# Second attention of a two-block transformer kernel: from sixteen steps to eight, with hand-written engine orders

### Which function is being tuned?

```python
def one_chunk(args):                 # chunked_relbias_attention, chunks of 64
    ...
    sc = jnp.einsum('bihd,bjhd->bhij', q_blk, kb).astype(jnp.float32) * scale
    sc = sc + bias[None]
    ...
    p = jax.nn.softmax(sc, axis=-1).astype(vb.dtype)
    return jnp.einsum('bhij,bjhd->bihd', p, vb)

def one_block(args):                 # block_causal_attention, 128 queries
    q_blk, i = args
    q_chunk = (i * Q_BLOCK + jnp.arange(Q_BLOCK)) // CHUNK
    sc = jnp.einsum('bqhd,bkhd->bhqk', q_blk, k).astype(jnp.float32) * scale
    mask = k_chunk[None, :] <= q_chunk[:, None]
    sc = jnp.where(mask[None, None], sc, NEG_INF)
    p = jax.nn.softmax(sc, axis=-1).astype(v.dtype)
    return jnp.einsum('bhqk,bkhd->bqhd', p, v)
```

### Which lines change?

The sixteen steps become eight, each of one pair of heads and both query tiles. The first head's scores of both tiles go into one bank and the second's into the other. For pairs 0 to 3 TensorE makes all four score matmuls in one call that alternates heads; for pairs 4 to 7 one call makes a head's two. The value products of both tiles are one call. Half of the copies that take the turned q and k out of PSUM go from ScalarE to VectorE, and one weight split of VectorE moves to a later place. The output projection of chunk 6 is one piece instead of two. Instead of a loop with a fixed lag, each engine's calls are listed one by one.

```diff
-        OUT_SPLIT = [(3, 5), (4, 7), (5, 9), (6, 11), (7, 13)]
-
-        def step(n):
-
-            pair, i = divmod(n, 2)
-            return pair, i, i + 1, sc[n % 3][:, 0:2 * P * (i + 1)].rearrange("p (h k) -> p h k", h=2)
+
+        def scores(p, i):
+
+            u = sc[p % 2] if i else sc[2][:, 256 - p % 2 * 256:512 - p % 2 * 256]
+            return u[:, 0:2 * P * (i + 1)].rearrange("p (h k) -> p h k", h=2)
+
+        def keyed(p, i):
+
+            return PT1[p % 2 if i else 2 + p % 2][:, 0:2 * P * (i + 1)]
 
...
+            def exps(p, i, hh):
+                j, u = 4 * p + 2 * (1 - i) + hh, scores(p, i)[:, hh, :]
+                e.wait_ge(s_add, j + 1)
+                e.activation(u, u, ACT.Exp, bias=sm[:, j:j + 1], scale=-1.0, accum_out=sr[:, j:j + 1]).then_inc(s_exp, 1)
+
+            def copied(m, i):
+                w = 2 * P * (i + 1)
+                e.wait_ge(s_tr, 2 * m + 2 - i)
+                if m >= 2:
+                    e.wait_ge(s_pv, m - 1)
+                e.activation(keyed(m, i), ps[TURN][:, 0:w], ACT.Copy).then_inc(s_pt, 1)
+
+            def high(m):
+                e.wait_ge(s_pv, m + 1)
+                e.activation(Hh[:, m, :], ps[OUT][:, m % 2 * L:(m % 2 + 1) * L], ACT.Copy).then_inc(s_hdh, 1)
 
...
+            exps(0, 1, 0)
+            exps(0, 1, 1)
+            heads_turned(0)
+            values(0)
+            exps(0, 0, 0)
+            exps(0, 0, 1)
+            exps(1, 1, 0)
+            copied(0, 1)
+            exps(1, 1, 1)
+            exps(1, 0, 0)
+            copied(0, 0)
+            exps(1, 0, 1)
+            exps(2, 1, 0)
+            exps(2, 1, 1)
+            values(1)
+            copied(1, 1)
+            exps(2, 0, 0)
+            exps(2, 0, 1)
+            heads_turned(2)
+            copied(1, 0)
...
+            exps(7, 1, 0)
+            copied(5, 0)
+            high(4)
+            copied(6, 1)
+            exps(7, 1, 1)
+            exps(7, 0, 0)
+            copied(6, 0)
+            split(CH["w_out2", 7])
+            high(5)
+            exps(7, 0, 1)
+            copied(7, 1)
+            high(6)
+            copied(7, 0)
+            high(7)
+            load_table(ACT.Silu)
...
+            def normed_rows(p, i):
+                j, u = 4 * p + 2 * (1 - i), scores(p, i)
+                r = sri[:, j:j + 2]
+                e.wait_ge(s_exp, j + 2)
+                e.reciprocal(r, sr[:, j:j + 2]).then_inc(s_rcp, 1)
+                e.wait_ge(s_rcp, 2 * p + 2 - i)
+                e.tensor_tensor(u, u, r.unsqueeze(2).broadcast_to([P, 2, u.shape[2]]), ALU.mult).then_inc(s_nrm, 1)
+
+            def biased(p, i, hh):
+                w, u, j = P * (i + 1), scores(p, i), 4 * p + 2 * (1 - i) + hh
+                if p == 0:
+                    e.wait_ge(s_bA, 16)
+                if p == 1 and i == 0:
+                    e.wait_ge(s_qr, 8)
+                if p >= 2:
+                    e.wait_ge(s_tr, 2 * (p - 2) + 2 - i)
+                e.wait_ge((s_sc0, s_sc)[hh], p + 1)
+                e.tensor_tensor_reduce(out=u[:, hh, :], in0=ps[SB[hh]][:, (1 - i) * 2 * P:(1 - i) * 2 * P + w],
+                                       in1=bias2(2 * p + hh, i, w), scale=-1.0 if p < 4 else -float(96 ** -0.5),
+                                       scalar=3e38, op0=ALU.add, op1=ALU.min, accum_out=sm[:, j:j + 1]).then_inc(s_add, 1)
+
+            def low(m):
+                e.wait_ge(s_hdh, m + 1)
+                e.tensor_tensor(Hl[:, m, :], ps[OUT][:, m % 2 * L:(m % 2 + 1) * L], Hh[:, m, :],
+                                ALU.subtract).then_inc(s_hdl, 1)
 
...
+            def heads_turned(m):
+
+                dst, g = ((kTb, "g_bk"), (qTb, "g_bq"))[m // 4]
+                i, n = divmod(m % 4, 2)
+                e.wait_ge(s_thP, m + 1)
+                e.tensor_scalar(dst[0:96, 4 * n:4 * n + 4, i * P:(i + 1) * P],
+                                ps[FB[i][n]][0:96, :].rearrange("p (h q) -> p h q", h=4),
+                                cols[0:96, COLS[g][0]:COLS[g][0] + 1], None, ALU.mult).then_inc(s_thD, 1)
+
+            k_scaled(0)
+            biased(0, 1, 0)
+            biased(0, 1, 1)
+            k_scaled(1)
+            biased(0, 0, 0)
+            biased(0, 0, 1)
+            k_scaled(2)
+            normed_rows(0, 1)
+            biased(1, 1, 0)
+            biased(1, 1, 1)
+            biased(1, 0, 0)
+            biased(1, 0, 1)
+            normed_rows(0, 0)
+            k_scaled(3)
+            biased(2, 1, 0)
+            biased(2, 1, 1)
+            normed_rows(1, 1)
+            biased(2, 0, 0)
+            biased(2, 0, 1)
+            heads_turned(1)
+            normed_rows(1, 0)
...
+            heads_turned(5)
+            heads_turned(7)
+            biased(4, 1, 0)
+            normed_rows(3, 1)
+            biased(4, 1, 1)
+            split(CH["w_out2", 2])
+            biased(4, 0, 0)
+            biased(4, 0, 1)
...
-            def attention(fill):
-
-
-                def score(n, hh):
-                    pair, i, blocks, _ = step(n)
-                    w = P * blocks
-                    o = ps[SB[n % 2]][:, hh * w:(hh + 1) * w]
-                    if pair < 4:
+            def scored(p, hh):
+
+                w = [P, 2 * P]
+                o = [ps[SB[hh]][:, (1 - i) * 2 * P:(1 - i) * 2 * P + w[i]] for i in range(2)]
+                for i in (1, 0):
+                    if p < 4:
                         r = slice(64 * hh, 64 * hh + 64)
-                        return e.matmul(o, qTa[r, pair, i * P:(i + 1) * P], kTa[r, pair, 0:w], start=True, stop=True)
-                    hd = 2 * pair + hh - 8
-                    return e.matmul(o, qTb[0:96, hd, i * P:(i + 1) * P], kTb[0:96, hd, 0:w], start=True, stop=True)
-
-                for n in range(STEPS + 3):
-                    if n == 0:
-                        e.wait_ge(s_qkTa, 4)
-                    if n == 8:
-                        e.wait_ge(s_thA, 8)
-                    if n < STEPS:
-                        if n >= 2:
-                            e.wait_ge(s_add, 2 * n - 2)
-                        score(n, 0).then_inc(s_sc0, 1)
-                    if n == 0:
-                        value_row(3, 0)
-                    m = n - 2
-                    if 0 <= m < STEPS:
-                        _, _, blocks, u = step(m)
-                        e.wait_ge(s_nrm, m + 1)
-                        if m:
-                            e.wait_ge(s_pt, m)
-                        else:
-                            e.wait_ge(s_va, 2)
-                        for c in range(blocks):
-                            for hh in range(2):
-                                mm = e.transpose(ps[TURN][:, (2 * c + hh) * P:(2 * c + hh + 1) * P],
-                                                 u[:, hh, c * P:(c + 1) * P], ident)
-                        mm.then_inc(s_tr, 1)
-                    if n < STEPS:
-                        e.wait_ge(s_sc0, n + 1)
-                        score(n, 1).then_inc(s_sc, 1)
-                    if n == 0:
-                        value_row(3, 1).then_inc(s_used, 1)
-                    m = n - 3
-                    if 0 <= m < STEPS:
-                        pair, _, blocks, _ = step(m)
-                        e.wait_ge(s_pt, m + 1)
-                        if m == 8:
-                            e.wait_ge(s_vb, 4)
-                        if m >= 2 and m % 2 == 0:
-                            e.wait_ge(s_hdl, m // 2)
-                        for c in range(blocks):
-                            for hh in range(2):
-                                hd = (2 * pair + hh) % 8
-                                mm = e.matmul(ps[OUT][64 * hh:64 * hh + 64, m % 4 * P:(m % 4 + 1) * P],
-                                              (Va if pair < 4 else Vb)[:, c, 64 * hd:64 * hd + 64],
-                                              PT1[m % 4][:, (2 * c + hh) * P:(2 * c + hh + 1) * P], start=(c == 0),
-                                              stop=(c == blocks - 1))
-                        mm.then_inc(s_pv, 1)
-                    fill(n)
+                        yield e.matmul(o[i], qTa[r, p, i * P:(i + 1) * P], kTa[r, p, 0:w[i]], start=True, stop=True)
+                    else:
+                        hd = 2 * p + hh - 8
+                        yield e.matmul(o[i], qTb[0:96, hd, i * P:(i + 1) * P], kTb[0:96, hd, 0:w[i]], start=True, stop=True)
+
+            def scored_both(p):
+
+                if p:
+                    e.wait_ge(s_add, 4 * p)
+                a, b = scored(p, 0), scored(p, 1)
+                next(a)
+                next(b)
+                next(a).then_inc(s_sc0, 1)
+                next(b).then_inc(s_sc, 1)
+
+            def scored_one(p, hh):
+                e.wait_ge(s_add, 4 * p - 1 + hh)
+                _, m = scored(p, hh)
+                m.then_inc((s_sc0, s_sc)[hh], 1)
+
+            def probs_turned(m, i):
+                u = scores(m, i)
+                e.wait_ge(s_nrm, 2 * m + 2 - i)
```

(288 more changed lines are left out.)

14 lines of the change are left out of this document (removed).

### What did one profiled run look like?

The page is one execution under the profiler, slowest core; times in us unless marked ns, Lnnn a source line. Parts: engine busy times, 40 slices in busy tenths (PEclk is TensorE's granted clock), DMA queues, the critical chain, the costliest instruction groups (busy, mean ns, idle before and its releaser), DMA issues.

```text
span 826.1 us, 12099 instructions
## 1 busy us (share of the span) xinstructions
PE 805.8 (98%) x4426; PEld 665.6 (81%) x4426; DVE 555.8 (67%) x971; ACT 468.2 (57%) x885; POOL 45.3 (5%) x63
## 2 busy tenths in 40 slices
PE   5999999899999999999999999999999999999996
PEld 2798767688888888788888888887677888888885
DVE  2389675778777676677666665597676676666652
ACT  4582576665445554566555554675776665555542
POOL 1010000100000000100000000059000000000000
PEclk9999999999999999999999999999999999999999
DMA  9997871349877655077666655184123386666501
GB/s 359 409 391 267 354 282 58 122 155 364 280 260 226 222 180 173 26 256 253 205 205 203 204 166 167 49 349 157 52 77 129 127 280 208 204 201 206 175 1 52
DMA packets 45243, 166.28 MB, mean 201 GB/s; under 512 B 4992, under 2 KB 5120, under 8 KB 44928
## 3 DMA queue, kind: packets, MB, share of 16 engines
q1 hardware_dynamic: 44896, 164.98, 58.5%
q10 hardware_dynamic: 288, 0.52, 0.2%
HBM read 164.43 MB, written 1.05 MB: 200 GB/s over the span
## 4 chain that ended last, share of the span: by engine, by line
PE 77%; ACT 2%; issue 1%; DVE 1%; POOL 0%; POOLq 0%; ACTq 0%; DVEq 0%
PE ps L1502 24%; PE ps L1504 13%; PE ps L1529 12%; PE ps L1531 11%; PE ps L1533 11%; PE ps L1729 1%; PE ps L1773 1%; PE ps L1812 1%; PE ps L1754 1%; ACT PT L538 1%; PE ps L1978 0%; PE ps L1731 0%; PE ps L1522 0%; PE ps L1524 0%; PE ps L1523 0%
## 5 line engine op out<-in xcount | busy, mean ns | idle before, releaser
L979 DVE TENSOR_TENSOR lo<-raw,hi 128x1024 fp32r<-128x1024 f32 (+2 forms) x247 | 293.7, 1217 | 98.3 <-ACT hi L526 98.2
L1502 PE MATMUL ps<-T,hi 128*128 128x512 f32 x864 | 303.7, 392 | 0.0
L526 ACT ACTIVATE hi<-raw 128x1024 fp32r<-128x1024 f32 (+2 forms) x247 | 249.6, 1044 | 15.4 <-DMA raw<-in_w_in_v 6.8
L1504 PE MATMUL ps<-T,lo 128*128 128x256 f32 x864 | 243.5, 282 | 0.0
L1502 PEld LDWEIGHTS ps<-T,hi 128*128 128x128 f32 x864 | 162.2, 188 | 35.1
L1529 PE MATMUL ps<-hi,T 128*128 128x512 f32 (+2 forms) x500 | 169.4, 396 | 0.4 <-DVE T L1218 0.4
L1531 PE MATMUL ps<-lo,T 128*128 128x512 f32 (+2 forms) x500 | 165.7, 389 | 0.0
L1533 PE MATMUL ps<-hi,T 128*128 128x512 f32 (+2 forms) x500 | 165.5, 389 | 0.0
L1504 PEld LDWEIGHTS ps<-T,lo 128*128 128x128 f32 x864 | 163.1, 189 | 2.4
L1533 PEld LDWEIGHTS ps<-hi,T 128*128 128x128 f32 x500 | 93.8, 188 | 19.8
L1531 PEld LDWEIGHTS ps<-lo,T 128*128 128x128 f32 x500 | 93.9, 188 | 19.2
(11 more groups left out here) (221 smaller groups left out, 757.9 us busy)
## 6 DMA issues: line engine op xcount, KB each, us to landing
raw<-in_ffn_down SPq DMA_DIRECT2D x44, 512.0 KB, 3.7
raw<-in_ffn_gate SPq DMA_DIRECT2D x40, 512.0 KB, 4.2
raw<-in_ffn_up SPq DMA_DIRECT2D x40, 512.0 KB, 4.0
raw<-in_w_mlp_out SPq DMA_DIRECT2D x32, 512.0 KB, 4.5
raw<-in_w_mlp_in SPq DMA_DIRECT2D x28, 512.0 KB, 4.3
raw<-in_w_mod_p SPq DMA_DIRECT2D x24, 512.0 KB, 6.6
raw<-in_w_mod_c SPq DMA_DIRECT2D x16, 512.0 KB, 5.9
raw<-in_w_out SPq DMA_DIRECT2D x16, 512.0 KB, 4.8
```

The source lines that it names most:

```text
L526: e.activation(HI[SLOT[h]][:, 0:w], raw[n % RAW][:, 0:w], ACT.Copy).then_inc(s_hi, 1)
L979: e.tensor_tensor(LO[SLOT[h]][:, 0:w], raw[n % RAW][:, 0:w], HI[SLOT[h]][:, 0:w], ALU.subtract).then_inc(s_lo, 1)
L1502: e.matmul(o, a[:, k * P:(k + 1) * P], X[:, k].rearrange("p s w -> p (s w)"), start=(k == 0), stop=(k == KT - 1), skip_group_check=True)
L1504: m = e.matmul(o[:, 0:L], b[:, k * P:(k + 1) * P], Xh[:, k, :], start=False, stop=(k == KT - 1), skip_group_check=True)
```

### How long did it take before?

| | |
|---|---|
| time, median of 3 | 828.15 us (828.08 to 828.53) |
| the profiled execution's own time | 827.97 us |
| span of its trace | 826.1 us |
| TensorE (PE) busy | 805.8 us (98%) |
| VectorE (DVE) busy | 555.8 us (67%) |
| ScalarE (ACT) busy | 468.2 us (57%) |
| chain that ended last | PE 77%, ACT 2%, issue 1%, DVE 1% |
| granted TensorE clock | 0.998 |

### What did the forecast say?

TensorE was taken to bound the second attention and the feed-forward part behind. Its savings of 5.0 to 7.1 us, against 1 to 2 us of new waits, gave about 5 us less: 823.2 us, range 820.0 to 826.8 us.

### Faster or slower?

Change in run time: -1.2%.

The changed kernel takes 818.46 us (817.68 to 818.51) against 828.12 us (827.56 to 828.53): a ratio of 0.9883, 95% interval 0.9871 to 0.9895. It is 9.7 us faster, where 823.2 us had been forecast with a range of 820.0 to 826.8 us: the right way, and twice the size.

The account below looks back on a forecast made before the run.

Parts of the forecast that it names:

- That TensorE bounds the stretch and what is won there stays: Second attention: TensorE busy 49.21 of 49.50 us; it bounds the feed-forward part behind too, so about 5 us won stays.
- The scores of width 64: Pairs 0 to 3: four score matmuls as one call, 0.7 to 1.2 us less a pair, 2.8 to 4.9 us in all.
- the end with full overlap: Pairs 0 to 3: a score call takes 0.85 us if the two heads overlap on the two halves of the rows.
- The scores of width 96: Pairs 4 to 7: two score calls in place of four, about 0.25 us less each pair, 1.0 us.
- the values: Value products of both tiles in one call: a switch of about 0.15 us saved for each of eight pairs, 1.2 us.
- the 0.15 us that had been forecast: Value products: the switch saved for each pair by making both tiles in one call, about 0.15 us.
- the flat 0.2 us for each small group: Second attention on TensorE: small groups, each between groups of another kind, carry some 0.2 us each.
- the price of the new order: Second attention: single score banks and VectorE's fuller load under fixed orders cost TensorE 1 to 2 us in new waits.
- the wait for single banks that had been forecast: Single score banks for each head make a pair's scores wait for VectorE's four additions of the pair before.

### Why the prediction had the direction right and the size wrong

The main cause of the measured 9.7 us: TensorE sets the pace of the second attention, and the same matmuls in fewer, larger groups take it less time. The stretch from the first scores to the second query tile's output projection fell from 52.13 to 42.25 us with 314 matmul records in both, in 50 groups in place of 77. About 2.6 of these 9.88 us are two heads of width 64 that run side by side; the other 7.3 us are what is left for hand-overs between groups and short waits. The new orders let TensorE keep that: with the paired score calls alone, in the old loops, more than half of what they won was lost in waits.

That TensorE bounds the stretch and what is won there stays: right. With each of the four width-64 score calls made 0.96 us longer, by a wait between the heads, the kernel took 3.8 us more. The 28.8 us behind the stretch showed the same work in both traces.

The scores of width 64 were to go from 2.08 us a pair to between 0.85 and 1.4 us, 2.8 to 4.9 us over four pairs. They went to 0.86 us, 5.02 us in all, just past the end with full overlap. With both heads reading the same half of the rows (the second then gets the first's scores), and nothing else changed, a call took 1.51 us and the kernel 821.28 us in place of 818.46. So about 2.6 us of the 5.02 are two heads running side by side, and 2.4 us are hand-overs between groups and the wait for the engine's own result, which no run separates at this width. The Trainium skill, "TensorEngine Tiling (Array Packing)", section Key Properties, says that different tiles of the array can load weights and multiply in parallel; this pair of runs agrees, 0.86 against 1.51 us.

The scores of width 96 were put at 1.0 us and gave 1.45 us; the values at 1.2 us, and they gave 1.42 us. A pair's two value groups took 0.37 and 0.59 us and the one call takes 0.81 us, the 0.15 us that had been forecast; the other 0.2 us are a single group before that stood 0.62 us in place of 0.37, ahead of a wait for scaled probabilities. The one run on the width-96 scores took away only the wait for TensorE's own result and won 0.3 us there, so the rest of that term, and the mechanism of the values, is read from the traces.

Two steps failed. The first is a term that the sum left out, put at nothing without a reason: the groups around the scores and values, which now stand among fewer and longer ones. Turning probabilities took 0.86 us less, the projections 0.79 us (about half of it because chunk 6 is one piece: 1.90 us in two pieces, 1.49 us in one) and turning q and k 0.34 us, 2.0 us together. The price of a small group is paid on both sides of it. Before, two transposes between width-64 score matmuls took 0.37 us, and between width-96 ones 0.22 us. That was in the timeline and I did not add it up. By the same rows the flat 0.2 us for each small group was wrong in kind: it fits width 64 (0.62 and 0.42 us, where width 96 takes 0.43 and 0.22 us at best), but scores of width 96 next to transposes or the projection lost next to nothing.

The second step that failed is the price of the new order: 1 to 2 us in new waits for TensorE, from single score banks and from VectorE's fuller load. None is to be seen. In the changed stretch TensorE's busy time is 42.25 of 42.25 us, while VectorE is busy for 34.57 and ScalarE for 35.35 us. The full busy time alone would not prove it, as it read 51.84 of 52.13 us before as well. But the four paired score calls take 0.85 to 0.86 us and the eight value calls 0.80 to 0.83 us, whatever stands around them, and when each paired call was made 0.96 us longer, the other kinds of group stayed within 0.03 us in their sums, where groups that held waits for the other engines would have become shorter. I read their load as a risk, and overlooked that much of their idle time before was each waiting for the other: VectorE 7.4 us for exponentials, ScalarE 6.6 us for additions. With the listed order 0.7 and 1.9 us of it are left. The fear itself was not empty. With the paired score call alone, in the old loops with their fixed lag, scores fell by 6.4 us but the other groups grew by 4.0 us, and the kernel took 825.66 us, 2.5 us better than the 828.21 us of the kernel before. TensorE stood idle there for 1.35 us ahead of score calls until VectorE's additions were done, which is the wait for single banks that had been forecast. So the paired scores are not the whole gain.

The sum of it: expected 6.05 us at mid-range less 1.5 us of waits, about 4.6 us. Measured 9.88 us, of which 1.2 us lie in width 64, 0.45 us in width 96, 0.2 us in the values, 2.0 us in groups left out and 1.5 us in waits that did not come.

What stays open: no run tried the new orders with the old small groups, the value products alone, or all eight copies of q and k left on ScalarE. So how much the orders are worth by themselves, and how much of that is in the move of the copies, is not shown. Nor did a run isolate why time is lost beside a width-64 group.

### What carries over to other kernels?

Where TensorE is fully busy with small float32 matmuls, count its time from group start to group start, by kind, over every kind in the stretch: here a lone score matmul of width 64 took 0.2 us more than one of width 96 at its best, and the transposes beside it lost 0.15 us more. Look first at the groups beside which time is lost; here a group of width-96 scores beside transposes lost next to none. Put matmuls that use different halves of the rows next to one another. Here the two heads also wrote to different banks, and no run tried one bank. Grouping makes results come in lumps, so look at the order of the engines behind as well: grouped scores alone kept 2.5 us here, and the whole change gave 9.7 us.

### What did the runs show of the hardware that was not expected?

- Two heads overlap fully even when all matmuls of the first are issued ahead of all of the second: 0.86 us in either order. I had expected 1.07 us. In both orders two matmuls begin within the call's first 0.1 us, and with both heads on the same rows only one. How the array does this no run here shows.
- Waiting for its own result costs TensorE little when other work stands between, and much when none does. The wait between the two heads made a call 1.82 us, 0.31 us above the 1.51 us that matmuls of the same sizes take in sequence without it. The own wait at width 96 cost 0.10 us behind two transposes and nothing that the trace shows behind four.
- A profile with TensorE at 98% busy held 9.88 us in one stretch that the same matmuls did not need in larger groups. Before and after, the stretch shows TensorE busy for all but 0.3 us; only the spacing of starts told the difference.
- Time is lost on both sides of a width-64 group: two transposes take 0.37 us between width-64 scores, 0.22 us between width-96 scores. Four width-64 matmuls in one call bear this once.
